# Decay inputs moved into the rotary key's projection tile, hinted branches out of expert bodies, and an earlier count of used pieces

### What is the reference?

```python
IN_A_SIZES = (MLA_Q_RANK, MLA_KV_RANK, MLA_ROPE_DIM,            # 256, 128, 64
              GLA_HEADS * GLA_DK, GLA_HEADS * GLA_DK,           # 256, 256
              GLA_HEADS * GLA_DV, GLA_HEADS * GLA_DV,           # 512, 512
              GLA_GATE_RANK, GLA_GATE_RANK)                     # 16, 16
parts = _split_cols(h @ w_in, IN_A_SIZES)      # c_q, c_kv, k_r, q, k, v, r, af, ab
...
la_f = jax.nn.log_sigmoid((af @ w_gf + b_gf).astype(jnp.float32)) / GLA_TAU
la_b = jax.nn.log_sigmoid((ab @ w_gb + b_gb).astype(jnp.float32)) / GLA_TAU
...
def expert_block(args):                        # blocks of 128 tokens of one expert
    xb, e = args
    return (jax.nn.silu(xb @ w_gate[e]) * (xb @ w_up[e])) @ w_down[e]
```

### What does the change do?

The input projection's columns are laid out anew on the host: the 16 columns of each decay input (`af`, `ab`) stand behind the rotary key's 64, at 64 and at 96 of the same 128-wide tile, with zeros between. The tile of their own, its piece of weights and its splits fall away; ScalarE copies the two out of rows 64 and 96 of the rotary key's bank, in the place of two VectorE copies. The If/Else around the expert bodies becomes explicit blocks; the one-block and the narrow body put a branch hint at their first instruction for the branch with which they end. In the one-block body TensorE adds 2 to `piece_used` at the body's start, for the two gate pieces that `expert_front` multiplied, where it was added with the first half of the up pieces.

```diff
-COLS_A = dict(cq=0, ckv=256, kr=384, gq=448, gk=704, gv=960, gr=1472, af=1984, ab=2000)
-IN_A = 2016
+COLS_A = dict(cq=0, ckv=256, kr=384, af=448, ab=480, gq=512, gk=768, gv=1024, gr=1536)
...
-    split_linear("gaf", "w_in_a", 0, COLS_A["af"], IN_A, "ab")
...
-    tiles.extend(["af", "ab"])
...
+        def by_kind(eng, name, e, kind, expert):
+
+            one, more, narrow, wide, end = (f"{name}_{e}_{x}" for x in ("one", "more", "narrow", "wide", "end"))
+            eng.br_cond(kind < 1, one, more)
+            with nc.body(one):
+                leave = eng.mark_branch_hint_location()
+                expert(e, 1)
+                eng.br(end).branch_hint(leave)
+            with nc.body(more):
+                eng.br_cond(kind < 2, narrow, wide)
+            with nc.body(narrow):
+                leave = eng.mark_branch_hint_location()
+                expert(e, 2, narrow=True)
+                eng.br(end).branch_hint(leave)
+            with nc.body(wide):
+                expert(e, 2)
+                eng.br(end)
+            nc.switch_bb(end)
...
-            split_linear(0, "ckv", [("ckv", (0, 128)), ("kr", (128, 192))])
+            split_linear(0, "ckv", [("ckv", (0, 128)), ("kr", (128, 256))])
...
-            split_linear(0, "gaf", [("af", (0, 16)), ("ab", (16, 32))])
...
-            wait_drained(pe, "af")
-            wait_drained(pe, "ab")
...
+                    nc.tensor.transpose(PS[:, 3, 0:128], IDENT, IDENT).then_inc(sem("piece_used"), 2)
                     nc.tensor.transpose(PS[:, 3, 0:128], IDENT, IDENT).then_inc(sem("gathered_1"), 1)
                     for half in range(2):
                         wait_low(g0 + 2 + half)
-                        token_rows(e, "u", 0, half, 0, blocks, narrow).then_inc(sem("piece_used"), 1 if half else 3)
+                        token_rows(e, "u", 0, half, 0, blocks, narrow).then_inc(sem("piece_used"), 1)
...
-                with pe.If(kind < 1):
-                    expert(e, 1)
-                with pe.Else():
-                    with pe.If(kind < 2):
-                        expert(e, 2, narrow=True)
-                    with pe.Else():
-                        expert(e, 2)
-                    pe.nop()
+                by_kind(pe, "pe", e, kind, expert)
...
+            for d in range(2):
+                nc.scalar.activation(AF[0:16, d, :], bank("kr")[64 + 32 * d:80 + 32 * d, :], ACT.Copy)
...
-            for d, name in enumerate(("af", "ab")):
-                wait_written(dve, name)
-                drain(V_.tensor_copy(AF[0:16, d, :], bank(name)[0:16, :]), name)
```

More of the change, by code:

```diff
@@ L402, in ff_high @@
             return TMP_R[:] if kt == 0 else H_R[:, T * ((kt - 1) % 8):T * ((kt - 1) % 8) + T]
-        STAGE_PIECES = [range(0, 9), range(9, 9 + FT), range(9 + FT, 20 + FT), range(20 + FT, 32 + FT)]
+        STAGE_PIECES = [range(0, 8), range(8, 8 + FT), range(8 + FT, 19 + FT), range(19 + FT, 31 + FT)]
         W_AT = [(6144, 14336, 16384), (19456, 4096, 6144), (4096, 6144, 19456), (14336, 16384, 18432)]
@@ L1308, in _ @@
             split(7)
-            split(8)
             for m in range(4):
@@ L1560, in _ @@
                 kind = act.value_load(FLAGS[0:1, e:e + 1], min_val=0, max_val=2)
[L1561 to L1568, removed]
+                by_kind(act, "act", e, kind, expert)
             act.wait_ge(sem("moe_sum"), 1)
@@ L1696, in _ @@
                     do(V_.scalar_tensor_tensor(part, part, SMALL[:, g:g + 1], RST[:], ALU.mult, ALU.mult), "lora_normed")
-            for k in (6, 7, 8):
+            for k in (6, 7):
                 split(k)
-            for d, name in enumerate(("af", "ab")):
-                wait_written(dve, name)
-                drain(V_.tensor_copy(AF[0:16, d, :], bank(name)[0:16, :]), name)
             for p in range(2):
@@ L2082, in _ @@
                 kind = dve.value_load(FLAGS[0:1, e:e + 1], min_val=0, max_val=2)
[L2083 to L2090, removed]
+                by_kind(dve, "dve", e, kind, expert)
             dve.wait_ge(sem("acc_done"), 4 * E + 1)
@@ L2151 @@
     by_tile = lambda v: v.reshape(-1, 128).T
+    w_in = np.zeros((1, D, 2048), np.float32)
+    for name, at, width in (("cq", 0, 448), ("gq", 448, 1536), ("af", 1984, 16), ("ab", 2000, 16)):
+        w_in[:, :, COLS_A[name]:COLS_A[name] + width] = a["w_in_a"][:, :, at:at + width]
+    a["w_in_a"] = w_in
     pieces = list(plan()[0])
```

### What does the profiler show before the change?

One profiled execution on the slowest core, in us unless ns is written; L12 is line 12 of the kernel. 1 busy time (PEld: TensorE's weight loads), 2 busy tenths in 40 slices (PEclk: granted clock), 3 DMA queues, 4 the chain that ended last, 5 costly groups with the idle time before them and its releaser, 6 DMA issues.

```text
span 2443.2 us, 26243 instructions
## 1 busy us (share of the span) xinstructions
PE 2255.6 (92%) x11072; PEld 1774.0 (73%) x11072; DVE 1376.7 (56%) x1303; ACT 1088.4 (45%) x1039; POOL 0.2 (0%) x4
## 2 busy tenths in 40 slices
PE   5999899799999979867899998999999999899996
PEld 2864675478878859646787877888878787788885
DVE  1415761332232152662787965556879698465696
ACT  2423311332222252242675754445757576444573
POOL 0000000000000000000000000000000000000000
PEclk9997878899999989878899999999999999999998
DMA  8130431422222242202397965666969698466593
GB/s 349 58 117 39 156 121 69 172 87 104 93 97 86 87 155 104 104 1 104 160 370 286 388 244 203 225 224 244 380 266 388 259 395 312 166 217 224 215 384 139
DMA packets 67040, 475.75 MB, mean 195 GB/s; under 512 B 7232, under 2 KB 8384, under 8 KB 9920
## 3 DMA queue, kind: packets, MB, share of 16 engines
q1 hardware_dynamic: 65840, 471.45, 50.6%
q10 hardware_dynamic: 1040, 2.10, 0.2%
HBM read 472.47 MB, written 1.05 MB: 194 GB/s over the span
## 4 chain that ended last, share of the span: by engine, by line
PE 82%; DVE 10%; ACT 4%; issue 2%; DMA 1%; DVEq 0%; ACTq 0%; SPq 0%
PE PS L576 78%; PE PS L865 2%; PE PS L1037 1%; DVE W_LO L1958 1%; DVE AREA L1820 1%; DMA X<-x_dram 1%; ACT W_HI L1208 1%; DVE X L1667 1%; ACT H L1251 1%; ACT AREA L1237 1%; DVE AREA L1658 1%; DVE STAT L1738 1%; DVE H L1624 0%; DVE W_LO L1644 0%; DVE AREA L1747 0%
## 5 line engine op out<-in xcount | busy, mean ns | idle before, releaser
L1958 DVE TENSOR_TENSOR W_LO<-RAW,W_HI 128x2048 fp32r<-128x2048 f32 x336 | 765.2, 2291 | 207.8 <-ACT W_HI L1208 205.8
L1208 ACT ACTIVATE W_HI<-RAW 128x2048 fp32r<-128x2048 f32 x336 | 638.8, 1914 | 235.5 <-PE PS L576 235.5
L576 PE MATMUL PS<-W_HI,XH 128*128 128x512 f32 x1120 | 449.5, 401 | 29.7 <-issue 17.3
L576 PE MATMUL PS<-W_LO,XH 128*128 128x512 f32 x1120 | 441.5, 394 | 0.0
L576 PE MATMUL PS<-W_HI,XL 128*128 128x512 f32 x896 | 355.0, 396 | 0.0
L576 PE MATMUL PS<-AREA_R 128*128 128x512 f32 (+2 forms) x960 | 350.2, 365 | 4.6 <-DVE W_LO L1644 1.8
L576 PE MATMUL PS<-H_R,AREA_R 128*128 128x512 f32 (+2 forms) x760 | 289.3, 381 | 0.0
L576 PEld LDWEIGHTS PS<-W_HI,XH 128*128 128x128 f32 x1120 | 214.0, 191 | 78.1 <-issue 23.8
L1644 DVE TENSOR_TENSOR W_LO<-RAW,AREA_R 128x2048 fp32r<-128x2048 f32 (+2 forms) x54 | 121.1, 2248 | 256.4 <-ACT AREA_R L1268 256.3
L576 PE MATMUL PS<-AREA 64*128 64x128 f32 (+6 forms) x1264 | 220.7, 376 | 32.5 <-issue 12.8
L576 PEld LDWEIGHTS PS<-W_LO,XH 128*128 128x128 f32 x1120 | 214.4, 191 | 43.2
(11 more groups left out here) (199 smaller groups left out, 2068.7 us busy)
## 6 DMA issues: line engine op xcount, KB each, us to landing
RAW<-stream_dram SPq DMA_DIRECT2D x444, 1024.0 KB, 5.4
X<-x_dram ACTq DMA_DIRECT2D x1, 2048.0 KB, 29.1
CONST<-const_dram SPq DMA_DIRECT2D x1, 1633.0 KB, 12.8
RAW<-stream_dram SPq DMA_DIRECT2D x2, 768.0 KB, 9.2
out_dram<-X SPq DMA_DIRECT2D x1, 1024.0 KB, 4.5
PARAM<-param_dram SPq DMA_DIRECT2D x1, 882.5 KB, 4.6
RAW<-stream_dram SPq DMA_DIRECT2D x1, 512.0 KB, 3.6
RAW<-stream_dram SPq DMA_DIRECT2D x1, 128.0 KB, 2.3
```

Source lines behind the costliest of these rows:

```text
L576: return nc.tensor.matmul(out, lhsT, rhs, start=start, stop=stop)
L1208: nc.scalar.activation(high_part(g, 0, PIECE), slot(n_pre + g), ACT.Copy).then_inc(sem("hi_made"), 1)
L1958: V_.tensor_tensor(low_part(g, 0, PIECE), slot(n_pre + g), high_part(g, 0, PIECE).bitcast(f32), ALU.subtract).then_inc(sem("lo_made"), 1)
```

### What were the times without the change?

| | before |
|---|---|
| median of 3 runs | 2438.09 us (2438.02 to 2443.33) |
| the profiled execution | 2445.07 us, span 2443.2 us |
| granted TensorE clock, mean | 0.941 of full |
| TensorE busy | 92% of the span |
| VectorE busy | 56% |
| ScalarE busy | 45% |
| chain that ended last: TensorE / VectorE / ScalarE / issue | 82% / 10% / 4% / 2% |

### Faster or slower?

Run time went down by 1.6%.

| | before | after |
|---|---|---|
| median | 2439.72 us (4 runs, 2438.02 to 2443.33) | 2399.19 us (4 runs, 2397.68 to 2401.34) |
| ratio, 95% interval | | 0.9835 (0.9821 to 0.9848) |
| profiled execution, its span | 2445.07 us, 2443.2 us | 2399.78 us, 2397.9 us |

The change takes 40.5 us off the median. The two profiled executions differ by 45.3 us, since the one of before was above its median.

The account below looks back on a forecast made before the run. TensorE was taken to bound the kernel in both places where the change acts. Tile 11.1, count 8.5 and hints 24 us sum to 44 us, so 2394 us, range 2382 to 2419.

Parts of the forecast that it names:

- The decay tile: In the input projections, its 48 matmuls of 16 columns fall away; as TensorE's own time in the chain, 11.1 us saved.
- The early count: In six one-block experts, counting one up half earlier closes ScalarE's wait before the fifth piece and TensorE's low-part waits: 8.5 us.
- The hints: At one-block exits, fetching target code in time removes TensorE's issue idle, clock loss and VectorE's exit: 29 us, counted as 24.
- The discount of 5 us: On the hints at one-block exits: 24 us counted instead of 29, since part of the wait may stay.
- The clock behind an exit: In the twelve matmuls after a one-block body, the lower clock costs about 2 us more in each of five exits.
- The last exit: One further exit at the end of the experts, with some 2 us on VectorE, counted within the hints' gain.
- The way to the other side: At eight entries, 4 us fetch stall and 2 us low clock; long bodies disturbed as much: near 2450 us, slower 0.02.

### Why the prediction held, and where it slipped

The forecast was 44 us and 2394 us; 40.5 us and 2399.19 us were measured. The main cause of the gain is the branch hint, and within it TensorE's: blocks and hints alone took 27.9 us (ratio 0.9886, 0.9863 to 0.9909), the same blocks without hints nothing (1.0004, 0.9990 to 1.0018), and the whole change with hints on TensorE only ran in 2398.4 us (ratio 0.9817), as fast as with all hints (2399.2 us, 0.9835).

- **The decay tile, 11.1 us forecast.** That its 48 matmuls, 16 columns wide and as long as full ones, are TensorE's own time and go in full was right. In the trace after, a gate operation behind the projections starts 11.4 us earlier; the shared tile alone took 13.7 us (9.5 to 17.8). The first expert starts 10.4 us earlier on the mean of the three kernels with it than on that of the five without. With the tile alone the experts' stretch was shorter too, by 4.1 us, of which 2.1 us are a stall of VectorE at its end that went as the code moved; this wasn't forecast.
- **The early count, 8.5 us forecast.** That ScalarE's fifth high part waited for a count which could come one up half earlier, and that TensorE's 1.45 us in each of six one-block experts close with it, was right. The count alone took 8.6 us (4.2 to 13), and all six waits were gone. It rested on one inexact reading: the 12.4 us of waits for low parts are 6 x 1.45 = 8.7 us and one of 3.75 us that is an exit.
- **The hints, 24 us forecast, 29 if nothing of the wait stayed.** That TensorE's idle time on issue behind a one-block body is the fetch of the code at the branch's target, and that a hint hides it, was right. Before, at each of five exits, one 16 KB packet of instructions starts while TensorE is idle, and TensorE goes on 2.5 to 2.7 us behind its start; with hints on TensorE no such packet lies in the last 4 us ahead of these fronts. The discount of 5 us was not needed: with blocks and hints alone no exit of a one-block body shows such idle time, the kernel was 27.9 us faster, and the time from the first expert's first product to the last squares was 29.6 us shorter than with the same blocks unhinted. The 17.3 us read as exits were in truth four exits (14.6 us), 2.5 us at the first expert, which no part of the change touches, and 0.2 us at a narrow exit. The fifth exit, 3.75 us, was booked in the profile on VectorE's low part. The two slips nearly cancel: five exits are 18.3 us.
- **The clock behind an exit, 2 us at each of five.** Right in kind and size. Behind expert 3 TensorE idled 3.9 us, the granted clock in the 19 us from 1802 was 0.82 of full and the next matmuls stood 0.43 us apart instead of 0.23; after the change, with the idle time gone, the 19 us from 1776 had 1.00. The 24 front products took 7.4, 8.3 and 8.2 us behind three such exits before, against 5.7 at the full clock, a loss of 1.6 to 2.6 us.
- **The last exit, some 2 us on VectorE.** The stall was read rightly: before, VectorE stood 2.1 us on issue ahead of its last squares, and with blocks and hints alone it doesn't; TensorE's last wait for it fell from 5.2 to 3.1 us. What the forecast missed is that the hint isn't the only thing that brings this. The shared tile alone, which has no hint, removes the stall as well (3.1 us), while with the early count alone it stays (5.3). So the 2 us are gained once, whichever part brings them. Why moving the code by the tile's instructions removes it is open.
- **The sum.** The terms were taken as additive. Alone the three parts measured 13.7, 8.6 and 27.9 us, some 50, each uncertain by 4 to 6 us; together they gave 40.5, a shortfall that is barely outside the uncertainty of the times. Count and hints do add (0.9846 measured without the tile, 0.9851 from the two alone). What fell short came when the tile joined them. Some 2 us of it are VectorE's stall at the last exit, which tile and hints each remove alone. And the time from the first expert's first product to the last squares was 5.9 us longer than without the tile: 1.1 and 1.3 us of idle time at the narrow exits, 1.0 us of waiting behind a stalled VectorE, and 1.6 us of lower clock in expert 0. The last is the tile's own cost and stands in its 13.7 us already: the 24 front products of expert 0 took 7.3 us in all three kernels with the shared tile and 5.7 us in all five without. At the narrow exits TensorE goes on 2.5 us behind the start of an instruction packet, so these are late fetches too; why they are late there is open.
- **What was luck.** That 44 us lie so near 40.5 owes something to two errors against each other: the parts alone gave some 50 us, and the discount of 5 us on the hints, which the hints didn't need, made up for about half of what the parts lost together.
- **The way to the other side**, a new fetch stall at each entry and disturbed fetching in long bodies, ending near 2450 us, did not come: the blocks without hints ran in 2444.2 us against 2444.3 before. Of it only the small stalls just named were seen.

The Trainium skill, in "Runtime: NRT & Kernel Launch", section "Instruction fetch mechanics", says that a taken branch whose target lies outside the engine's window of instructions forces a fetch of the target before execution can go on. The traces agree with such a stall: 2.7 to 3.9 us on TensorE and 3.5 to 4.0 us on ScalarE at the unhinted exits of one-block bodies, and none on TensorE at the hinted ones; a packet of instructions starts inside each of these idle times. How large the window is no run here shows. In "Advanced Engine Details and Errata", section "Control Flow Timing", it gives about 51 ns for a branch that is always taken; no run here isolates the branch itself; the unhinted exits cost over fifty times that figure.

### What carries over to other kernels?

In an unrolled program with runtime branches, look for idle time on "issue" just behind the end of a body: here it cost the bounding engine 3 to 4 us and 2 us more of low clock each time, and a hint set at the body's first instruction, some 560 matmuls and their weight loads ahead of its branch on TensorE, removed it. Hint the bounding engine first; the others were covered by 5.5 us of work prepared in advance, and their hints gave nothing measurable. A wait that is booked on another engine may still be the waiting engine's own stall, and a wait on issue need not lie at a branch: before summing such rows, place each of them in time. An instruction packet that starts inside the idle time tells that the engine's own code was late. And savings measured one by one can hold the same stall twice.

### What was not expected of the hardware?

- ScalarE's 3.85 us and VectorE's stalls at the exits cost nearly nothing without their hints: 2398.4 us against 2399.2.
- VectorE still stalled on issue behind some hinted exits: 3.0 and 3.6 us behind experts 0 and 4 in the whole change, 3.3, 4.0 and 4.5 us behind experts 0, 1 and 5 in the change without the tile.
- A hinted exit isn't always free on TensorE either: 1.07 and 1.26 us at the narrow exits of the whole change, 0.35 and 0.06 us in a kernel with the same TensorE code and no hints on the other two engines. With the tile alone, without any hint, it stood 0.51 and 1.69 us behind the first of them.
